# Memory values of a hybrid decoder layer: one float32 product replaced by three products of split operands

### Which function is being tuned?

```python
def _mem_kv(mem, ln_mem, w_mem_kv):                 # mem (1, 256, 1024), w_mem_kv (1024, 1024)
    k, v = jnp.split(_rms_norm(mem, ln_mem) @ w_mem_kv, 2, axis=-1)
    return k.reshape(Bsz, M, 4, 128), v.reshape(Bsz, M, 4, 128)

def _mem_attend(q, mk, mv):
    logits = jnp.einsum('bqhd,bshd->bhqs', q, mk) * (C_HD ** -0.5)
    o = jnp.einsum('bhqs,bshd->bqhd', jax.nn.softmax(logits, axis=-1), mv)

def _layer(...):
    mem_k_p, mem_v_p = _mem_kv(mem_prompt, ln_mem, w_mem_kv)     # both are also outputs
    # DeltaNet: chunks of keys and values, a unit lower triangular system for each, then a scan over states
    sol = lax.linalg.triangular_solve(a + eye, rhs, left_side=True, lower=True, unit_diagonal=True)
```

### What does the change do?

The product `mv` is made of three products of float32r operands: high memory times high weights, low memory times high weights, high memory times low weights. ScalarE copies the memory (128x2048) and the four panels (128x1024 each) to float32r, which gives the high parts; GpSimd subtracts those from the originals, which gives the low parts. The high parts and the low memory go to the place of `big`, the low weights overwrite their ring slots. Since `big` is in use until the product is done, its zeroing moves behind it. The new steps are `ms` (memory) and `vs` (one panel each).

```diff
-          ("rope",), ... ("qc", 1), ("mk", 0), ("qconv",), ("zero",), ("qdec",), ("mk", 1),
-          ("mk", 2), ("qnorm",), ("as", 0), ("mk", 3), ("qdn",), ("as", 1), ("as", 2), ("as", 3), ("asoft",), ("kq",), ("inv", 1), ("mv",)]
+          ("rope",), ... ("qc", 1), ("mk", 0), ("qconv",), ("ms",), ("vs", 0), ("vs", 1), ("qdec",), ("mk", 1),
+          ("mk", 2), ("qnorm",), ("as", 0), ("mk", 3), ("vs", 2), ("vs", 3), ("qdn",), ("as", 1), ("as", 2), ("as", 3), ("asoft",), ("kq",), ("inv", 1),
+          ("mv",), ("zero",)]
...
+    mem_hi, mem_lo = (part(w_lo_, o, KT, MEM) for o in (0, 6144))
+    mv_hi = [w_lo_[:, 2048 + 1024 * i:3072 + 1024 * i] for i in range(4)]
+    mv_slot = [(first["mv",] + i) % RING for i in range(4)]
+    mv_lo = [w_hi0[:, 1024 * r:1024 * r + 1024] for r in mv_slot]
...
                 for i in range(4):
-                    landed(a + i)
-                    for k in (2 * i, 2 * i + 1):
-                        for s in range(2):
-                            mm = pe.matmul(psum[:, bank_of(step + (s,)), :], memT[:, k, P * s:P * s + P],
-                                           ring[:, (a + i) % RING, 512 * (k % 2):512 * (k % 2) + 512], start=(k == 0), stop=(k == KT - 1))
+                    for part_, (x, w) in enumerate(((mem_hi, mv_hi[i]), (mem_lo, mv_hi[i]), (mem_hi, mv_lo[i]))):
+                        pe.wait_ge(*((sem["ml_ok"], i + 2) if part_ == 2 else (sem["mh_ok"], i + 2) if part_ == 0 else (sem["ml_ok"], 1)))
+                        for k in (2 * i, 2 * i + 1):
+                            for s in range(2):
+                                mm = pe.matmul(psum[:, bank_of(step + (s,)), :], x[:, k, P * s:P * s + P], w[:, 512 * (k % 2):512 * (k % 2) + 512],
+                                               start=(part_ == k == 0), stop=(part_ == 2 and k == KT - 1))
                     mm.then_inc(sem["panel"], 1)
...
+            elif kind == "ms":
+
+                wait("xn_ok", 2 * turn[4])
+                wait("gemm", 8 * NJ)
+                fn(ACT.Copy, mem_hi, memT, "mh_ok")
+            elif kind == "vs":
+
+                i = arg[0]
+                a = first["mv",] + i
+                wait(f"w{a % RING}", 16 * (a // RING) + 16)
+                fn(ACT.Copy, mv_hi[i], ring[:, a % RING], "mh_ok")
...
+            elif kind == "ms":
+                wait("mh_ok", 1)
+                for k in (0, 4):
+                    op = pool.tensor_tensor(mem_lo[:, k:k + 4], memT[:, k:k + 4], mem_hi[:, k:k + 4].bitcast(F32), ALU.subtract)
+                to(op, "ml_ok")
+            elif kind == "vs":
+                i = arg[0]
+                wait("mh_ok", i + 2)
+                for c in (0, 512):
+                    op = pool.tensor_tensor(mv_lo[i][:, c:c + 512], ring[:, mv_slot[i], c:c + 512], mv_hi[i][:, c:c + 512].bitcast(F32), ALU.subtract)
+                to(op, "ml_ok")
             elif kind == "zero":
 
+                wait("panel", first["mv",] + 4)
                 for x in (big[:], S[:]):
                     to(pool.memset(x, 0.0), "wz_ok")
```

More of the change, by code:

```diff
@@ L106, in schedule @@
     s += [("qa", 0), ("pa", 5), ("qa", 1), ("prep", 6), ("ka",), ("pa", 6), ("qb", 0), ("prep", 7), ("dg", 4), ("qb", 1), ("pa", 7), ("dm", 4), ("va",),
-          ("rope",), ("xn", 4), ("inv", 0), ("z", 0), ("z", 1), ("vtok",), ("qc", 0), ("qc", 1), ("mk", 0), ("qconv",), ("zero",), ("qdec",), ("mk", 1),
-          ("mk", 2), ("qnorm",), ("as", 0), ("mk", 3), ("qdn",), ("as", 1), ("as", 2), ("as", 3), ("asoft",), ("kq",), ("inv", 1), ("mv",)]
+          ("rope",), ("xn", 4), ("inv", 0), ("z", 0), ("z", 1), ("vtok",), ("qc", 0), ("qc", 1), ("mk", 0), ("qconv",), ("ms",), ("vs", 0), ("vs", 1), ("qdec",), ("mk", 1),
+          ("mk", 2), ("qnorm",), ("as", 0), ("mk", 3), ("vs", 2), ("vs", 3), ("qdn",), ("as", 1), ("as", 2), ("as", 3), ("asoft",), ("kq",), ("inv", 1),
+          ("mv",), ("zero",)]
     take = iter([("gate", m, n) for m in range(KT) for n in range(3)])
@@ L272, in build @@
     cb_hi, cb_lo = part(cb_hi_, 0, 9, BH), cc[:, :, 0:BH]
+    number, ready, first, n_panels = units()
     hp = lambda j: part(hpre, SLOT * j, KT, W0)
@@ L311, in build @@
     osq, orr, otm = (part(big, 4096 + 512 * i, BH, P) for i in range(3))
-    names = """k_in k2_in v_in wba_in x_in0 x_in0b x_in1 x_in2 x_in3 t0 t1 t2 kvw0 kvw0b kvw1 kvw2 kvw3 xh_ok xl_ok wh_ok sq_ok wl2_ok d_in c_in w0 w1 w2
+    names = """k_in k2_in v_in wba_in x_in0 x_in0b x_in1 x_in2 x_in3 t0 t1 t2 kvw0 kvw0b kvw1 kvw2 kvw3 xh_ok xl_ok wh_ok sq_ok wl2_ok mh_ok ml_ok d_in c_in w0 w1 w2
         w3 w4 w5 panel gemm out0 out1 out2 init own_dve own_pool ss_ok rr_ok dg_ok n_mm xn_ok ba_mm ba_cp bt_mm
@@ L322, in build @@
     steps = schedule()
-    number, ready, first, n_panels = units()
     dec_at, before = {}, 0
```

### Where does the old version spend its time?

The page is one execution under the profiler, slowest core; times in us unless marked ns, Lnnn a source line. Parts: engine busy times, 40 slices in busy tenths (PEclk is TensorE's granted clock), DMA queues, the critical chain, the costliest instruction groups (busy, mean ns, idle before and its releaser), DMA issues.

```text
span 522.9 us, 9910 instructions; the slowest of 8 cores (519.2 to 522.9 us)
## 1 busy us (share of the span) xinstructions
PE 487.2 (93%) x4107; PEld 448.4 (86%) x4107; DVE 237.7 (45%) x531; ACT 176.3 (34%) x346; POOL 109.7 (21%) x124
## 2 busy tenths in 40 slices
PE   2689999999999999899899999999998999999995
PEld 1488988989999997548779899998998999999994
DVE  0477797666751896685313456532206111111002
ACT  2655846365566223523825112112012100000101
POOL 0193440335542690022000000001520000000001
PEclk9798999899999999799989999999998999999999
DMA  8972630002436684145628222136995999999991
GB/s 229 336 209 79 167 103 1 1 1 82 162 111 213 194 276 136 39 150 175 183 81 266 97 83 81 41 123 198 307 332 179 299 290 298 292 284 277 293 294 44
DMA packets 29788, 91.61 MB, mean 175 GB/s; under 512 B 3464, under 2 KB 8604, under 8 KB 29232
## 3 DMA queue, kind: packets, MB, share of 16 engines
q1 hardware_dynamic: 29600, 90.92, 55.9%
q10 hardware_dynamic: 144, 0.05, 0.1%
HBM read 88.61 MB, written 2.42 MB: 174 GB/s over the span
## 4 chain that ended last, share of the span: by engine, by line
PE 78%; DVE 9%; ACT 8%; issue 2%; DMA 2%; POOL 1%; SPq 0%; DVEq 0%; ACTq 0%
PE psum L492 40%; PE psum L573 14%; PE psum L497 6%; PE psum L627 3%; DVE tmp L1432 2%; ACT z L967 2%; DVE tmp L1433 2%; ACT big L967 2%; DMA kc<-in_k_const 2%; ACT L965 1%; ACT bT L967 1%; POOL x_lo L361 1%; PE psum L539 1%; PE psum L939 1%; PE psum L579 1%
## 5 line engine op out<-in xcount | busy, mean ns | idle before, releaser
L492 PE MATMUL psum<-hlast,ring 128*128 128x132 f32 (+2 forms) x672 | 86.0, 285 | 0.0
L492 PEld LDWEIGHTS psum<-hlast,ring 128*128 128x128 f32 x672 | 81.0, 191 | 2.8 <-issue 1.3
L492 PE MATMUL psum<-vb,ring 128*128 128x132 f32 x672 | 75.9, 276 | 0.0
L492 PEld LDWEIGHTS psum<-vb,ring 128*128 128x128 f32 x672 | 75.8, 190 | 0.0
L1372 DVE SCALAR_TENSOR_TENSOR z<-psum,vec,z 128x256 f32<-128x256 f32 x96 | 46.5, 484 | 3.4
L965 ACT ACT_TABLE_LOAD x26 | 33.4, 1283 | 41.3 <-DVE z L1372 16.0
L573 PE MATMUL psum<-x_lo,w_hi 128*128 128x260 f32 (+1 forms) x280 | 40.9, 291 | 0.6 <-POOL x_lo L361 0.6
L492 PE MATMUL psum<-at,ring 128*128 128x132 f32 x352 | 39.8, 276 | 0.0
L492 PEld LDWEIGHTS psum<-at,ring 128*128 128x128 f32 x352 | 39.7, 190 | 0.0
L573 PEld LDWEIGHTS psum<-x_lo,w_hi 128*128 128x128 f32 x280 | 37.2, 195 | 1.3 <-POOL x_lo L361 0.8
L1708 DVE TENSOR_TENSOR big<-psum,rb 128x264 f32<-128x264 f32 x22 | 9.4, 432 | 59.2 <-PE psum L492 56.9
(11 more groups left out here) (364 smaller groups left out, 799.9 us busy)
## 6 DMA issues: line engine op xcount, KB each, us to landing
ring<-in_wp SPq DMA_DIRECT2D x130, 512.0 KB, 5.5
at<-in_xt SPq DMA_DIRECT2D x7, 512.0 KB, 11.7
kvw<-in_kvw SPq DMA_DIRECT2D x3, 1024.0 KB, 15.1
ring<-in_wp SPq DMA_DIRECT2D x8, 384.0 KB, 5.7
hpre<-in_xw SPq DMA_DIRECT2D x2, 1040.0 KB, 16.0
hlast<-in_xw SPq DMA_DIRECT2D x1, 1056.0 KB, 9.0
hpre<-in_xw SPq DMA_DIRECT2D x2, 520.0 KB, 6.7
kvw<-in_kvw SPq DMA_DIRECT2D x2, 512.0 KB, 9.5
```

The costliest lines, as they stand in the source:

```text
L492: mm = pe.matmul(out, ring[:, a % RING, P * b:P * b + P], rhs(k0 + i), start=(k0 + i == 0), stop=(k0 + i == last - 1))
```

### What were the times without the change?

| what | value |
|---|---|
| time, median of 3 runs | 526.31 us (524.96 to 596.91) |
| profiled execution: time, span of its slowest core | 524.68 us, 522.9 us |
| busy: TensorE, VectorE, ScalarE, GpSimd | 487.2, 237.7, 176.3, 109.7 us |
| 200 to 210 us: TensorE busy, granted clock | 8.88 us of 10.00, 1.00 |
| 210 to 217.3 us: TensorE busy, granted clock | 6.16 us of 7.30, 0.55 |
| chain that ended last, 182 to 217 us | VectorE L1432 and L1433 (183.75 to 204.1), `qdec` on VectorE to 206.06, ScalarE 206.06 to 210.53, TensorE L652 from 210.53 |
| idle just before TensorE's weight load of L652 at 210.53 | 2.06 us, ended by ScalarE's write of `ac` |
| ScalarE idle before 206.06 us | 8.39 us, ended by VectorE's `ac` (L1474) |
| GpSimd idle before 221.35 us | 25.25 us, ended by VectorE's `asm` (L1503) |
| zeroing of `big` on GpSimd | 187.47 us, 6.93 us long |
| first copy of inverses into `big`: GpSimd, VectorE, ScalarE | 234.31, 248.64, 250.34 us |

### What did the forecast say?

It took a chain through VectorE's inversion, decode convolution and ScalarE to bound the kernel, then TensorE alone from about 217 us; 6.4 + 2.1 - 3.4 = plus 5.1 us gave 531 us, range 523.5 to 537 us.

### What happened to the run time?

The edit cost 2.0% of the run time.

The kernel takes 536.88 us (median of 4 runs, 535.71 to 558.93) against 526.14 us before: ratio 1.0204, 95% interval 1.0174 to 1.0235, about 10.7 us slower. Runs in a slower state, in which cores of one die or both show a lower granted clock, are left out of the comparisons, and since the kernel before had only such runs beside the experiments, these are read against 526.1 and 536.9 us and by stretches of their traces.

The account below looks back on a forecast made before the run.

Parts of the forecast that it names:

- VectorE beside GpSimd: In the inversion: six GpSimd subtractions, some 10 us, slow VectorE's steps, about four per three operations; plus 6.4 us.
- The last two copies on ScalarE: Before the write TensorE awaits for the scores: the last two panels' copies, 1.05 us each, add plus 2.1 us.
- The product: TensorE's float32 product of 13.93 us becomes 48 float32r operations of about 10.5 us, wholly on the path; minus 3.4 us.
- Nothing for the zeroing and what follows: Zeroing of 6.93 us, now ending near 243 us, precedes VectorE's and ScalarE's first writes there; counted as nothing.
- The shift stays to the end: After the product: the prefetch follows TensorE, so the summed shift of plus 5.1 us reaches the kernel's end.

### Why the prediction named the right cause and half its size

Predicted were 531 us, 5.1 more than before, and no change beyond 2% as by far the likeliest; measured were 536.88 us and a ratio of 1.0204 (1.0174 to 1.0235), about 10.7 us more. The main cause of the slower kernel is that GpSimd's subtractions hold VectorE's inversion, on the chain that TensorE waits for: the inversion's first 22 pairs took 28.2 us in place of 20.4, 7.9 us of the 10.4 that the change adds on the profiled core (10.0 to 10.5 on the others). With the subtractions replaced by fills of zeros, and all else kept, they took 20.4 us again. Of the 5.3 us between the predicted 5.1 and the 10.4, 2.7 were put at nothing (what follows the product), 1.5 are the hold on the inversion, 1.0 the product's gain and 0.3 a term left out, less 0.2 on the copies.

- **VectorE beside GpSimd, predicted plus 6.4 us, measured plus 7.9.** The mechanism held, its sizes were off. The pace is about 1.0 us of the miss: the prediction took four VectorE steps to three GpSimd operations, from a part of the trace before in which one step of 0.21 us slipped between two operations. In the changed kernel it was one to one: steps of 0.42 us lasted 2.47 and 2.45 us beside subtractions of about 2.4, and 1.35 to 1.37 us beside those of about 1.4. The other 0.5 us are the subtractions themselves, 10.5 us for the six in place of 10. Cut into pieces of 256 elements, the same subtractions let the inversion finish in 24.4 us. The Trainium skill, SBUF — State Buffer, section "Who interferes with whom", says that a VectorE instruction with two SBUF inputs contends with a GpSimd instruction that reads SBUF, not with one that only writes it. By that rule fills are free, and the trace agrees: beside GpSimd's memsets the steps took 0.41 and 0.42 us.
- **The last two copies on ScalarE, predicted plus 2.1 us, measured plus 1.9.** They stood between ScalarE's read of the keys and the write that TensorE awaits. Moved behind it, the scores went on 1.9 us sooner. Another 0.3 us were added between there and the product, and the prediction had no term for them: beside these two panels' subtractions a VectorE step of 16 elements took 1.25 us in place of 0.16, ahead of the masking of the scores. With fills in place of the subtractions that stretch was 6.4 to 7.0 us (7.2 to 7.3 after the change, 6.9 to 7.0 before).
- **The product, predicted minus 3.4 us, measured minus 2.4.** The mechanism held, the size was off, and the sum does not follow from its rows: 10.5 us for 48 operations are 0.219 us each, less than either of the two start distances it names (0.31 and 0.23 us). At 0.23 us they come to 11.0. Measured were 11.37: three panels of 12 operations took 2.77 us each, 0.231 us an operation, and the first 3.05 us. It began with TensorE still granted 0.50, that is 1.2 GHz, as in the 7.4 us before it; ahead of those TensorE had been busy for 1.78 us of 12.
- **Nothing for the zeroing and what follows, measured plus 2.7 us.** This step failed, and it is the largest miss. The prediction looked at VectorE's and ScalarE's first writes into the zeroed place and passed over GpSimd's own; and it had TensorE alone set the end from 217 us on, while the chain behind the product leaves TensorE for ScalarE at 247.7 us before the change and for VectorE at 247.6 us after it. TensorE's part is 2.4 us shorter while VectorE's is not, and the zeroing runs until 247.9 us, so GpSimd's two copies of inverses, 4.0 us, now fall beside the second softmax. A VectorE step of four elements lasted 1.53 us in place of 0.16, and ScalarE's start on its own copies came 1.1 us later, counted from the product. The zeroing is not needed for this: the inverses were ready at 246.4 us, and copies begun then would by estimate (246.4 and 4.0 us) still have lasted past the step's start at 248.8 us. Letting the copies wait for that step freed it (0.16 us) but moved the hold to the next one (2.96 us in place of 1.22) and gained nothing; no run left the copies out, so the 1.1 us are read from the trace. The other 1.6 us are TensorE's clock: a gate group of 2.07 us took 3.60 us, in a stretch with a granted clock of 0.66. A run that only moved the last two panels' copies and subtractions bears the split out: on two of its cores this group took 2.07 us, and the loss behind the product was 1.1 us there and 2.7 on the other six.
- **The shift stays to the end.** This held: 10.39 us at the first product of the scan with the mask, and 235.4 us from there to the end in both.

The sum: 7.9 + 1.9 + 0.3 - 2.4 + 1.1 + 1.6 = 10.4 us. With zeros for the low parts and the two copies behind the awaited write, the kernel took 525.3 to 526.2 us. So the hold and the copies explain the loss, and what is left of the change gains nothing by the end, because the shorter product's 2.4 us are lost between its end and the decode product.

### What carries over to other kernels?

Work moved to an idle GpSimd is not free when VectorE is on the chain with steps that read two tensors from SBUF, the on-chip memory: count one held step for each GpSimd operation that reads SBUF, and price the hold as GpSimd's time less that of the held steps (here 10.5 less 2.5 us, 7.9 measured). Steps with one input were held too: a copy of 36 elements took 0.59 us in place of 0.18 beside pieces of 256, the scaling of four elements 1.53 in place of 0.16. VectorE steps with one of their two inputs in PSUM, TensorE's output memory, were not: the masking of the scores took 0.41 us a step beside the last subtractions, as before the change. Place such operations where VectorE waits anyway, or find a form that only writes. And when one engine's part of a stage becomes shorter, look at which transfers or copies of the others now fall beside the steps that follow.

### What was not expected of the hardware?

TensorE's granted clock in the decode part differed between kernels, and between cores that ran the same kernel, for the same order of work. In the changed kernel TensorE was busy for 3.05 of 5 us from 265 us on, at 1.00, and 0.66 was granted in the 5 us after it; before the change, with 3.05 of 5 us busy from 255 us on, 1.00 was granted after it as well. With zeros for the low parts the clock of core 1 was 0.50 from 260 to 275 us although TensorE was busy throughout, and the stretch from the decode product to the scan took 29.1 us in place of 24.8 on that core. With only the last two panels' copies moved, three of eight cores showed this and the others did not, 117.0 against 111.3 to 111.8 us from the inversion to the scan. What decides between them stays open; it is up to 5.8 us, more than the product's whole gain, and in two experiments it hid from the measured time a step that the trace shows to be faster.
